# A decoder layer on eight cores: loads, transposes and small stores placed in other slots

### Which function is being tuned?

```python
def _swiglu(x, w13, w2):
    gate, up = jnp.split(x @ w13, 2, axis=-1)
    return (jax.nn.silu(gate) * up) @ w2

def _mixer(h, S0, buf_k, buf_v, lb, w_in, attn_sink, attn_norm_g, hgrn_norm_g, w_out):
    qa, ka, va, hq, hf, hi, hg = jnp.split(h @ w_in, offs, axis=-1)
    # window attention (with the caches in the sample group); returns the new caches nk, nv
    oa = _rms_norm(oa, attn_norm_g)
    # recurrent group: gated linear recurrence on the states; returns the new states S
    oh, S = _hgrn2(fq, kin, vin, logf, S0)
    oh = _rms_norm(oh, hgrn_norm_g) * jax.nn.silu(hg)
    return jnp.concatenate([oa, oh], axis=-1) @ w_out, S, nk, nv

def _decoder_layer(x, ...):
    x = _layer_norm(ALPHA * x + 0.5 * _swiglu(x, ffn1_w13, ffn1_w2), ln1_g, ln1_b)
    y, S, nk, nv = _mixer(x, S0, buf_k, buf_v, lb, w_in, attn_sink, attn_norm_g, hgrn_norm_g, w_out)
    x = _layer_norm(ALPHA * x + y, ln2_g, ln2_b)
    x = _layer_norm(ALPHA * x + 0.5 * _swiglu(x, ffn2_w13, ffn2_w2), ln3_g, ln3_b)
    return x, S, nk, nv
```

### What does the change do?

Five moves; nothing that is computed changes.

- Unit 0: the loads of the first two residual rows are issued when the gate-up product of slot 8 is done, those of the first norm's scale and shift at slot 12; before, all four are issued at the very start.
- The transposes of the next unit's x (units 0 to 6) stand at slots 22, 24, 26, 28 instead of 23, 25, 27, 29.
- Unit 6: the 32 stores of 8 new cache rows each are issued four per slot in slots 2 to 9, instead of all in slot 11.
- Unit 6: the initial-state loads 4 and 5 stay at slot 11, 6 and 7 go to slot 12; the first two masked copies of the values are made at slot 10 instead of 11.
- Unit 6: the second norm's scale and shift are loaded at slot 16 instead of 4.

```diff
@@ make_plan
             b = g + 23 + 2 * m
             if u < 7:
-                at(b, ("xt", u + 1, m))
+                at(b - 1, ("xt", u + 1, m))
@@ vector
+        def sav():
+            e.wait_ge(a_m.h, a_m["shi",])
+            masked(0)
+            masked(1)
+
...
         def sst(i):
-            if i == 0:
-                e.wait_ge(a_m.h, a_m["shi",])
-                masked(0)
-                masked(1)
             e.wait_ge(p_m.h, p_m["sup", i])
@@ sync, beside(u, s)
             if smp and s == 11:
                 e.wait_ge(p_m.h, p_m["pv", TS, 0, 1])
                 e.wait_ge(v_m.h, v_m["shg",])
-                for i in range(4, 8):
-                    s0_load(i)
+                s0_load(4)
+                s0_load(5)
+            if smp and s == 12:
+                s0_load(6)
+                s0_load(7)
+            if smp and 2 <= s < 10:
+                e.wait_ge(a_m.h, a_m["skv",])
                 for i, dst in ((0, ck_s), (1, cv_s)):
-                    for b in range(16):
+                    for b in (2 * s - 4, 2 * s - 3):
                         e.dma_start(out=dst[b, 120:128, :], in_=sKV[8 * b:8 * b + 8, 128 * i:128 * i + 128]).then_inc(d_ks[i].h, d_ks[i].t(b))
@@ sync, start
-        for n in range(2):
-            load_row(n)
-        e.dma_start(out=LNAg, in_=lnp[0:1, :].to_broadcast([128, 1024])).then_inc(d_lna[0].h, d_lna[0].t(0))
-        e.dma_start(out=LNAb, in_=lnp[1:2, :].to_broadcast([128, 1024])).then_inc(d_lna[1].h, d_lna[1].t(0))
         for u in range(16):
             for s in range(30):
+                if u == 0 and s == 8:
+                    e.wait_ge(p_f.h, p_f[0, "u", 8])
+                    for n in range(2):
+                        load_row(n)
+                if u == 0 and s == 12:
+                    e.wait_ge(p_f.h, p_f[0, "u", 12])
+                    e.dma_start(out=LNAg, in_=lnp[0:1, :].to_broadcast([128, 1024])).then_inc(d_lna[0].h, d_lna[0].t(0))
+                    e.dma_start(out=LNAb, in_=lnp[1:2, :].to_broadcast([128, 1024])).then_inc(d_lna[1].h, d_lna[1].t(0))
...
-                if u == 6 and s == 4:
+                if u == 6 and s == 16:
                     k = XON["X", 5, 3]
                     for j in (k, k - 1):
                         e.wait_ge(d_xo[j % 2].h, d_xo[j % 2][j])
```

More of the change, by code:

```diff
@@ L1345, in vector @@
         steps = {"R": r1, "N": n1, "R2": r2, "N2": n2, "scan": scan, "kq": kq, "hq": hq, "qq": qq, "hg": hg, "sc": sc, "pv": pv, "soa": soa, "ka": ka, "ou": ou,
-                 "on": on, "shq": shq, "shg": shg, "sln": sln, "skq": skq, "ssc": ssc, "ska": ska, "sst": sst, "son": son}
+                 "on": on, "shq": shq, "shg": shg, "sln": sln, "skq": skq, "ssc": ssc, "ska": ska, "sav": sav, "sst": sst, "son": son}
         for i in (1, 2, 3, 4):
```

### What did one profiled run look like?

One profiled execution on the slowest core, in us unless ns is written; L12 is line 12 of the kernel. 1 busy time (PEld: TensorE's weight loads), 2 busy tenths in 40 slices (PEclk: granted clock), 3 DMA queues, 4 the chain that ended last, 5 costly groups with the idle time before them and its releaser, 6 DMA issues.

```text
span 2554.3 us, 43147 instructions; the slowest of 8 cores (2541.8 to 2554.3 us)
## 1 busy us (share of the span) xinstructions
PE 2485.0 (97%) x14008; PEld 1208.9 (47%) x14008; DVE 1249.1 (49%) x2049; ACT 868.4 (34%) x1922; POOL 468.9 (18%) x650
## 2 busy tenths in 40 slices
PE   6999999999998799999999999999999999999998
PEld 3544444444444344544544544444444445445553
DVE  1241414233233555655756655756755656557414
ACT  2221212121214225525526425335245255155120
POOL 3001111111010211312402312312212213113000
PEclk9999999999999899999999999999999999999999
DMA  9959656363747764466654454553543544544431
GB/s 163 167 129 233 150 96 131 57 139 54 146 74 210 211 206 157 162 192 200 198 205 135 139 209 133 178 174 125 190 157 133 182 149 158 182 138 155 148 116 58
DMA packets 132407, 391.83 MB, mean 153 GB/s; under 512 B 20272, under 2 KB 41008, under 8 KB 130096
## 3 DMA queue, kind: packets, MB, share of 16 engines
q1 hardware_dynamic: 114000, 338.60, 40.6%
q0 software_dynamic: 18192, 50.47, 14.0%
HBM read 359.92 MB, written 98.83 MB: 180 GB/s over the span
## 4 chain that ended last, share of the span: by engine, by line
PE 95%; DMA 2%; SPq 1%; issue 0%; ACT 0%; DVE 0%; POOL 0%; POOLq 0%; ACTq 0%; DVEq 0%
PE ps L505 46%; PE ps L533 25%; PE ps L570 7%; PE ps L606 5%; PE ps L690 4%; PE ps L511 2%; PE ps L623 1%; DMA R<-w13a 1%; SPq L1669 1%; PE ps L634 1%; PE ps L558 1%; PE ps L550 1%; PE ps L581 1%; DMA R<-win_b 1%; DMA R<-w13a_b 1%; PE ps L542 0%
## 5 line engine op out<-in xcount | busy, mean ns | idle before, releaser
L505 PE MATMUL ps<-XT,R 128*128 128x512 bf16 x5632 | 1263.5, 380 | 33.9 <-DMA R<-w13a_b 19.0
L505 PEld LDWEIGHTS ps<-XT,R 128*128 128x128 bf16 x5632 | 544.9, 98 | 675.0 <-issue 48.4
L533 PE MATMUL ps<-W,HT 128*128 128x512 bf16 x2816 | 621.7, 379 | 0.0
L1134 DVE TENSOR_TENSOR HT<-SIL,ps 128x512 bf16<-128x512 f32 x352 | 242.2, 688 | 483.5 <-PE ps L505 297.9
L533 PEld LDWEIGHTS ps<-W,HT 128*128 128x128 bf16 x2816 | 272.6, 98 | 315.8
L1131 DVE SCALAR_TENSOR_TENSOR SIL<-SIL,ps 128x512 f32<-128x512 f32 x198 | 135.9, 686 | 373.8 <-PE ps L505 285.5
L1146 DVE SCALAR_TENSOR_TENSOR XR<-ps,XR 128x512 f32<-128x512 f32 x198 | 132.2, 687 | 247.5 <-PE ps L533 164.3
L845 ACT ACTIVATE SIL<-ps 128x512 f32<-128x512 f32 x154 | 92.1, 598 | 410.6 <-PE ps L505 410.5
L843 ACT ACTIVATE SIL<-ps 128x512 f32<-128x512 f32 x198 | 119.0, 601 | 287.1 <-PE ps L505 286.1
L1383 POOL TENSOR_TENSOR lnst<-lnst,cc 128x1 f32<-128x1 f32 x99 | 26.8, 271 | 921.7 <-DVE lnst L1152 921.7
L570 PE MATMUL ps<-XM,R 128*128 128x512 bf16 x832 | 187.4, 379 | 0.0
(11 more groups left out here) (198 smaller groups left out, 2016.1 us busy)
## 6 DMA issues: line engine op xcount, KB each, us to landing
R<-w13b_b SPq DMA_DIRECT2D x176, 512.0 KB, 3.7
R<-win_b SPq DMA_DIRECT2D x99, 512.0 KB, 4.2
x_d<-XR SPq DMA_DIRECT2D x66, 512.0 KB, 5.4
XR<-x_d SPq DMA_DIRECT2D x66, 512.0 KB, 4.6
R<-w13a_b SPq DMA_DIRECT2D x41, 512.0 KB, 4.9
R<-wout_b SPq DMA_DIRECT2D x36, 512.0 KB, 4.5
XR<-xin SPq DMA_DIRECT2D x33, 512.0 KB, 6.3
y<-XR SPq DMA_DIRECT2D x33, 512.0 KB, 2.9
```

The lines of the kernel that those rows point to most:

```text
L505: x = e.matmul(ps[pr + i][:], lhsT=R4[:, sl, kc, i * 128:(i + 1) * 128], rhs=XT[:, kc, :], start=(kc == 0), stop=(kc == 7))
L533: x = e.matmul(ps[b][:], lhsT=hTs[u > 0][:, j, :] if m == S else HT[:, j, m * 128:(m + 1) * 128], rhs=W2[:, j * 1024 + h * 512:j * 1024 + ...
L1134: e.tensor_tensor(out=HT[:, j, :], in0=SIL[j % 2][:], in1=ps[pr + 1][:], op=ALU.mult).then_inc(v_f.h, v_f.t((u, j)))
```

### How long did it take before?

| | before |
|---|---|
| time of the kernel, median of 3 | 2555.67 us (lowest 2554.74) |
| the profiled execution's own time | 2555.85 us |
| its span on the slowest core (core 5) | 2554.3 us; the other cores 2541.8 to 2553.2 us |
| TensorE busy | 2485.0 us, 97% |
| VectorE, ScalarE, GpSimd busy | 49%, 34%, 18% |
| TensorE between 800 and 960 us (unit 6 lies here) | 133.81 of 160 us busy, granted clock 0.94 |
| 16 gate-up matmuls undisturbed | 3.61 us |
| granted clock between 865 and 872 us | 0.50 |
| DMA engines busy between 28 and 160 us | 0.86 |

### What happened to the run time?

Change in run time: -0.72%.

| | before | after |
|---|---|---|
| median of 5 runs | 2555.67 us | 2538.08 us |
| profiled execution | 2555.85 us | 2538.08 us |
| span of the slowest core | 2554.3 us (core 5) | 2536.5 us (core 0; core 5: 2534.7) |
| ratio after / before | | 0.9928, 95% interval [0.991, 0.9946] |
| TensorE busy | 2485.0 us, 97% | 2487.8 us, 98% |

The change is faster by 0.7%, within the 2% called the same. The medians of a kernel's time in this document are over all its runs, while the ratios leave out those in which the cores of a die ran at a lower clock; without these the medians of the pair above are 2555.2 and 2535.8 us, 19.4 us apart instead of 17.6.

The account below looks back on a forecast made before the run. TensorE was taken as busy for 97% of the span, so only its idle time and the slow matmuls behind it could be won back. Sum: 24 + 8 + 1.5 = 33.5 us, giving 2522 us, range 2511 to 2538.

Parts of the forecast that it names:

- the issue queue as the limit: Unit 6: the in-order sync queue, issuing 32 small cache stores, delays the gate-up weights; TensorE stands 10.98 us.
- the transposes: Six unit boundaries: a transpose one slot earlier lets a down product cover ScalarE's last copy of transposed x, 8 us.
- 24 us for unit 6: Sample's unit: 13 us from spread stores, 9 from norm loads at slot 16, about 2 from earlier masks.
- 13 us forecast for the stores: Unit 6: small stores spread over slots 2 to 9 cost about 1.9 us of issue per slot; 13 us return.
- 11.7 us around the early norm loads: Unit 6: 7.64 us queue wait, 1.3 of slow matmuls, 2.7 for an input-projection piece; 9 expected back.
- The earlier masked copies of the values: Unit 6: making the masks earlier adds about 2 us of gain.
- 1.5 us won at the start: Unit 0: an earlier first matmul mostly becomes a wait for the last down-weight quarter, landing at 128.0 us; 1.5 us gained.

### Why was the prediction right in direction and off in size?

The forecast was 2522 us, 33.5 us faster, in a range of 2511 to 2538; the kernel took 2538.08 us against 2555.67, 17.6 us faster, a little over half the gain forecast and 0.08 us beyond the slow end of the range. That the direction came out right rests on causes rightly named; that the time came so near the range at all also rests on two gains that the forecast did not hold, 0.9 us in units 1 to 5 and 1.55 us at the boundary to unit 7.

**The main cause of what was won** is the sample's unit (unit 6), and in it the 32 small stores of new cache rows. In one block they held the sync queue for 17.9 us with the DMA engines 33% busy over the block and 4% in its last microseconds; the gate-up weights behind them came late, TensorE stood 10.98 us and ran its next 16 matmuls in 5.99 instead of 3.61 us. Spread over eight slots, that wait is gone, and unit 6 fell from 175.97 to 159.46 us on the slowest core of before. With the stores put back into one block (and two state loads with them), unit 6 took 167.2 us (median over the cores) against 153.6 to 158.8 in the runs that keep them spread. The ratio to the kernel before was 0.9962, against 0.9921 on the same chip with the stores spread and the norm loads put back, and 0.9928 and 0.9940 for the changed kernel on two others. With both moves of this unit undone the kernel took 2549.32 us against 2536.34 on the same chip.

**Right: the issue queue as the limit.** The Trainium skill, Perfetto Trace Analysis, section "What 'DMA-bound' means", says that a solid row of issue slices on the issuing engine's track is descriptor generation and not data movement. The trace agrees: 17.9 us of issue for 128 KB (32 stores of 8 rows of 512 bytes) beside mostly idle DMA engines.

**Right: the transposes.** Eight us were forecast for ScalarE's copy at six unit boundaries. The wait is gone at all six; units 1 to 5 became 1.51 us shorter each, 7.6 us together, on every core and in every run with the new slots, and the sixth boundary counts to unit 0.

**Wrong in size: 24 us for unit 6; it was 16.5 (core 5).** Of the 13 us forecast for the stores about 9.1 came: the wait of 10.98 and 2.38 us of slow matmuls became a wait of 2.62 and 1.69. Of the 11.7 us around the early norm loads, 9 were forecast and 7.3 came: the load of the input-projection piece still cost 3.38 us and 1.02 of slow matmuls. The earlier masked copies of the values gave 0.6 instead of 2 (1.81 us before, 1.23 now). Unforeseen are 1.5 us lost to the load of transposed x (a wait of 1.79 us against 0.34) and 1.55 us won at the boundary to unit 7, where a wait for VectorE is gone that had stood on two of the eight cores; these five make 17.0, and small waits and slow matmuls take off the half microsecond that is left. The failed step is the claim that norm loads moved from slot 4 to 16 cost nothing in the new place. At slot 16 they go out just ahead of a gate-up load, which takes 10.17 us to land with the DMA engines full. With these loads alone put back at slot 4, the late wait was gone, the early one back, and the kernel kept its ratio (0.9921 against 0.9928): 9.4 us of waits and slow matmuls there, 8.7 here. Beside the block of stores their place matters more: undoing both moves cost up to 4.8 us of unit 6 more than undoing the stores', but those runs were on different chips, so the size is not settled.

**Wrong in sign: 1.5 us won at the start.** Loads moved away from the start were to bring the first matmul forward, and most of that to turn into a wait for the first down weights. That mechanism was named rightly: the first matmul moves from 27.96 to 18.60 us, but the last quarter of the down weights does not come sooner. Two things were mis-sized. The quarter was counted as landing when it did before, and it came later: 110.1 us after its issue before, 112.9 after (medians over the cores), so that TensorE waited 10.3 us on core 5. The trace shows a reason for the 2.6 us: the third residual row's load, 0.5 MB issued in slot 21, moved up with TensorE from 126.9 to 117.8 us and now shares the DMA engines with that quarter. And no price was put on the clock: between 120 and 140 us the mean granted clock was 0.66, between the levels of 2.4 and 1.2 GHz, and the 28 matmuls behind the wait took 8.92 us instead of 6.0. Unit 0 became 2.6 us longer although its boundary wait of 1.35 us is gone too, so the late loads cost about 4 us: 10.3 of wait and 2.9 of slow matmuls less the 9.1 by which the down product began sooner. With them back at the start, unit 0 took 174.2 us against 177.4 and 177.7 on the same chip. The Trainium skill, TensorE: Matmul & The Clock Gate, section "What's actually happening", says that an idle array falls back to the half-rate clock and that activity releases it. The rows behind the long waits agree, here and in unit 6 (5.30 us for 16 matmuls behind a wait of 2.62 us, against 3.61), while the five matmuls behind a wait of 1.62 us were not slow (1.24 us). A forecast that turns one long wait into another has to carry that second price.

**What the bytes were worth.** With the two norm loads of unit 0 (1 MB) held until that quarter had landed, it came 4.6 to 7.0 us sooner than in two runs without that edit on the same chip, unit 0 took 170.8 us instead of 177.4 and 177.7, and the kernel had a ratio of 0.9886, outside the changed kernel's interval of 0.991 to 0.9946. This shows that transfers still ahead of the down weights, and not the moment of the first matmul, end unit 0. The Trainium skill, DMA: Bandwidth & Descriptors, section "Issuing engines are not separate DMA queues", states that transfers started by different engines end up on the same 16 DMA engines and interleave; the loads here are the sync engine's and the weights GpSimd's, and the landing times agree.

**Not foreseen: unit 8 and the slowest core.** Unit 8 grew by 1.8 us on core 5, with a new wait of 1.5 us for output-projection weights; three of the other cores kept theirs at 181.83, four took 182.3 to 183.8. Why is open. And the slowest core changed: core 0 had only 164.7 us in unit 6 before, so it had little to win, and it set the end of the profiled execution; in two other executions cores 2 and 4 did.

On core 5 the account closes: 33.5 forecast, less 7.5 in unit 6, less 5.5 in unit 0 (2.85 of gain forecast, the boundary's share with it, and 2.6 lost), less 1.8 in unit 8, plus 0.9 in units 1 to 5, is 19.6, as the trace shows, and 1.8 of it is lost to the new slowest core.

### What carries over to other kernels?

An in-order queue that feeds weights should get small stores a few at a time: look for a solid row of issue beside idle DMA engines. Before moving a load to start an engine sooner, find what that engine will wait for next, and move the bytes behind that, not just away from the start. A load moved to a "quiet" slot is put ahead of another one; count the wait it makes there, and the slow clock after a long wait. Ask too which loads are tied to the progress of the engine that is brought forward: they come forward with it.

### What did the runs show of the hardware that was not expected?

- The cores of the kernel before differ in unit 6 by 11.3 us with the same program: cores 0, 2, 4, 6 take 164.7 to 168.3 us, cores 1, 3, 5, 7 take 172.5 to 176.0. The slowest, not the median, pays, and part of the gain is that this spread fell to 5.6 us (156.3 to 161.9).
- The last down-weight quarter landed later when the row and norm loads came in the middle instead of at the start: 112.9 against 110.1 us after its issue, and on one other chip about 110 against 108.3. The bytes ahead are not the same: the 0.5 MB of the next row's load move up too. In the run that took 1 MB out from ahead the quarter came 5.2 to 5.7 us sooner (medians over the cores), which makes 2.6 to 2.9 us of 0.5 MB, an estimate that covers the difference.
- The same code took different times in the three sets of runs: unit 0 of the changed kernel had a median of 177.4 (as in the run with the stores put back, whose unit 0 is unchanged), 179.4 and 180.0 us.
